# Hybrid encoder layer: memory tokens' norm, keys and values beside the differential branch's output pass, memory queries and attention in slots of one tile

### Which function is being tuned?

```python
mk, mv = jnp.split(_rms(mem, mem_norm[l]) @ mem_w_kv[l], 2, axis=-1)
mq = _rms(mq.reshape(B, S, MEM_HEADS, MEM_DH), mem_q_norm[l])
mk = _rms(mk.reshape(B, M, MEM_HEADS, MEM_DH), mem_k_norm[l])
mo = _mem_attention(mq, mk, mv.reshape(B, M, MEM_HEADS, MEM_DH))
mem_out = mo.reshape(B, S, MEM_Q_W) @ mem_w_o[l]

g = jax.nn.sigmoid(gates + b_gate[l]).reshape(B, S, N_BRANCHES, D_MODEL)
merged = g[:, :, 0] * ret_out + g[:, :, 1] * diff_out + g[:, :, 2] * mem_out
```

### What does the change do?

The work on the memory tokens moves out of the memory stage. Their loads are issued by SP in front of the differential branch's output pass; norm, transposes, key and value projections and the norm of the keys are put behind chosen units of that pass on PE, ACT and DVE (`mem_early_*`), and the loads of key and value weights alternate with those of the pass in the list.

The norm of a key or query row is another sequence: ACT copies the raw row from PSUM, POOL squares it, DVE sums and makes the mean, POOL takes the inverse root (power -0.5), DVE scales the row. There is no gain multiply per row: the gains of query and key are multiplied with each other once and go into the keys as they are copied out of their transposes.

Query projection and attention share one loop of 40 slots. Slot i projects tile i, transposes the row of tile i-3, and does scores or sums and values of one attention unit. The transposed queries are kept for two blocks of 512 tokens, not for 2048; there are three buffers for raw rows and for scaled rows; one exponential covers both halves of the memory tokens.

```diff
+            if a == 2:
+                mem_early_pe(pe, K, u)
...
+def mem_kv_pe(pe, K, i):
+    g, mt = divmod(i, 2)
+    key = K.wplan[("m", "kv", g)]
+    wv = K.slots[key[0]][:, :].rearrange("p (k n) -> p k n", k=8)
+    if mt == 0:
+        pe.wait_ge(*sem_at(K, key))
...
+    for k in range(8):
+        ins = pe.matmul(K.ps[6 + mt], K.MNT[:, k, mt * 128:(mt + 1) * 128], wv[:, k, :], start=k == 0, stop=k == 7)
+    ins.then_inc(K.m_kv, 1)
+
+
+def mem_turn_pe(pe, K, n):
+    bank = 4 + n % 2 if n < 4 else 2
+    pe.wait_ge(K.m_nrm, n + 1)
...
+    for j in range(4):
+        ins = pe.transpose(K.psb[bank][:, j * 128:(j + 1) * 128], K.mQB[n % 3][:, j * 128:(j + 1) * 128], K.ident[:])
+    ins.then_inc(K.m_qtr, 1)
+
+
+def mem_early_pe(pe, K, u):
+    if u in (4, 5):
+        mt = u - 4
+        pe.wait_ge(K.m_xn, mt + 1)
+        for k in range(8):
+            ins = pe.transpose(K.psb[4 + mt][:, k * 128:(k + 1) * 128], K.mXN[mt][:, k * 128:(k + 1) * 128], K.ident[:])
+        ins.then_inc(K.m_tr, 1)
+    kv = {10: 0, 11: 1, 18: 2, 19: 3, 24: 4, 25: 5, 28: 6, 29: 7}
+    if u in kv:
+        mem_kv_pe(pe, K, kv[u])
+    turn = {15: 0, 16: 1, 23: 2, 24: 3}
+    if u in turn:
+        mem_turn_pe(pe, K, turn[u])
+
+
+def mem_raw_act(act, K, n):
...
+        act.wait_ge(K.m_q, n - 3)
+        if n >= 7:
+            act.wait_ge(K.m_nrm, n - 2)
+        dst, src = K.mRAW[(n - 4) % 3], K.ps[n % 2]
+    act.activation(dst, src, AF.Copy).then_inc(K.m_raw, 1)
+
+
+def mem_early_act(act, K, u):
+    if u in (0, 1):
+        act.wait_ge(K.s_mem[u], 16)
+        act.activation(K.mXN[u], K.mWK[u], AF.Square, scale=D ** -0.5, accum_out=K.small[:, 24 + u:25 + u]).then_inc(K.m_ss, 1)
...
+    raw = {11: 0, 12: 1, 19: 2, 20: 3}
...
+    val = {25: 0, 26: 1, 29: 2, 30: 3}
...
+def mem_mean_dve(dve, K, n):
+    dve.wait_ge(K.m_sqr, n + 1)
+    if n >= 2:
+        dve.wait_ge(K.m_nrm, n - 1)
+    dve.reduce_sum(mem_ms(K, n), K.mSQ[n % 2].rearrange("p (g d) -> p g d", g=2), AX.X).then_inc(K.m_red, 1)
+    dve.wait_ge(K.m_red, n + 1)
+    dve.tensor_scalar(mem_ms(K, n), mem_ms(K, n), 1.0 / 256.0, EPS, ALU.mult, ALU.add).then_inc(K.m_var, 1)
+
+
+def mem_scale_dve(dve, K, n):
+    dve.wait_ge(K.m_pow, n + 1)
...
+    dve.tensor_tensor(K.mQB[n % 3].rearrange("p (g d) -> p g d", g=2), mem_row(K, n).rearrange("p (g d) -> p g d", g=2),
+                      mem_ms(K, n).to_broadcast([128, 2, 256]), ALU.mult).then_inc(K.m_nrm, 1)
...
+    mean = {13: 0, 14: 1, 21: 2, 22: 3}
...
+    scale = {14: 0, 15: 1, 22: 2, 23: 3}
...
+def mem_square_pool(pool, K, n, behind):
+    pool.wait_ge(*behind)
+    pool.wait_ge(K.m_raw, n + 1)
+    if n >= 2:
+        pool.wait_ge(K.m_red, n - 1)
+    pool.tensor_tensor(K.mSQ[n % 2], mem_row(K, n), mem_row(K, n), ALU.mult).then_inc(K.m_sqr, 1)
+
+
+def mem_power_pool(pool, K, n, behind):
+    pool.wait_ge(*behind)
+    pool.wait_ge(K.m_var, n + 1)
+    pool.tensor_tensor(mem_ms(K, n), mem_ms(K, n), K.neghalf[:, 0:2], ALU.pow).then_inc(K.m_pow, 1)
...
+    load(pool, K, ("m", "kv", 2))
+    mem_square_pool(pool, K, 2, (K.m_pow, 2))
+    mem_square_pool(pool, K, 3, (K.m_sqr, 3))
+    mem_power_pool(pool, K, 2, (K.m_sqr, 4))
+    mem_power_pool(pool, K, 3, (K.m_pow, 3))
+    load(pool, K, ("a", 2, 6))
...
+    for i in range(33):
+        if i < 32:
+            mem_square_pool(pool, K, 4 + i, (K.m_sqr, 5) if i == 1 else (K.m_pow, 4 if i == 0 else 3 + i))
+        if i > 0:
+            mem_power_pool(pool, K, 3 + i, (K.m_sqr, 5 + i if i < 32 else 36))
+        if i == 20:
+            load(pool, K, ("a", 3, 2))
+    load(pool, K, ("a", 3, 3))
...
 def mem_pe(pe, K):
...
+    for i in range(40):
+        if i < 32:
+            half, t = divmod(i, 16)
...
+            if i >= 2:
+                pe.wait_ge(K.m_raw, 4 + i - 1)
+            for k in range(8):
+                ins = pe.matmul(ps[i % 2], K.HT[:, k, t * 128:(t + 1) * 128], wv[:, k, :], start=k == 0, stop=k == 7)
+            ins.then_inc(K.m_q, 1)
+        if 3 <= i < 35:
+            mem_turn_pe(pe, K, 4 + i - 3)
+        what, a = mem_step(i)
...
 def mem_dve(dve, K):
...
+    for i in range(1, 41):
+        if 2 <= i < 34:
+            mem_scale_dve(dve, K, 4 + i - 2)
+        if i <= 32:
+            mem_mean_dve(dve, K, 4 + i - 1)
+        what, a = mem_step(i - 1)
+        if what == "values":
...
+            dve.wait_ge(K.m_rcp, a + 1)
+            dve.wait_ge(K.m_pv, a + 1)
             for c in range(2):
...
-    mid += [("a", 2, dc) for dc in range(8)]
-    mid += [("m", "kv", i) for i in range(4)] + [("m", "q", i) for i in range(2)]
+    mid += [("a", 2, dc) for dc in range(4)]
+    mid += [("m", "kv", 0), ("a", 2, 4), ("m", "kv", 1), ("a", 2, 5), ("m", "kv", 2), ("a", 2, 6), ("m", "kv", 3), ("a", 2, 7)]
+    mid += [("m", "q", i) for i in range(2)]
...
-            for i in range(2, 5):
+            for i in range(2, 4):
                 barrier(sp, K, i)
             mem_sp(sp, K)
-            barrier(sp, K, 5)
+            for i in range(4, 6):
+                barrier(sp, K, i)
```

More of the change, by code:

```diff
@@ L588, in apply_act @@
             dtab_act(act, K, u)
+        if a == 2:
+            mem_early_act(act, K, u)
 def apply_dve(dve, K, a):
@@ L615, in apply_dve @@
             second(u - 1)
+        if a == 2:
+            mem_early_dve(dve, K, u)
     if a > 1:
@@ L1619, in proj, with mem_step, mem_unit @@
+def mem_step(i):
+    if i < 8:
+        return None, None
+    m, r = divmod(i - 8, 4)
+    return ("scores", "values")[r % 2], 2 * m + r // 2
+def mem_unit(a):
+    m, hh = divmod(a, 2)
+    return m // 4, hh, m % 4
+def mem_pe(pe, K):
+    ps = K.ps
+    for i in range(40):
+        if i < 32:
+            half, t = divmod(i, 16)
+            key = K.wplan[("m", "q", half)]
+            wv = K.slots[key[0]][:, :].rearrange("p (k n) -> p k n", k=8)
             if t == 0:
                 pe.wait_ge(*sem_at(K, key))
-                pe.wait_ge(K.m_mv, 4)
@@ new lines, in mem_pe @@
+            if i >= 2:
[6 more added lines that the diff above has]
+        what, a = mem_step(i)
+        if what is None:
+            continue
+        half, hh, qb = mem_unit(a)
+        h = half * 2 + hh
+        if what == "scores":
+            if hh == 0:
+                pe.wait_ge(K.m_qc, 4 + 4 * (a // 2 + 1))
+            if a == 0:
+                pe.wait_ge(K.m_qc, 8)
+            else:
+                pe.wait_ge(K.m_exp, a)
+            for mt in range(2):
+                for c in range(2):
+                    ins = pe.matmul(ps[3 + mt], K.MKT[:, h * 2 + c, mt * 128:(mt + 1) * 128], K.MQT[(a // 2) % 2][:, hh * 2 + c, :],
+                                    start=c == 0, stop=c == 1)
+            ins.then_inc(K.m_sc, 1)
+        else:
+            pe.wait_ge(K.m_exp, a + 1)
+            if a == 0:
+                pe.wait_ge(K.m_mv, 4)
+            else:
+                pe.wait_ge(K.m_ln, a)
+            for mt in range(2):
+                ins = pe.matmul(ps[7], K.ones[:], K.PTm[:, mt, :], start=mt == 0, stop=mt == 1)
+            ins.then_inc(K.m_sum, 1)
+            if a > 0:
+                pe.wait_ge(K.m_out, 2 * a)
+            for c in range(2):
+                for mt in range(2):
+                    ins = pe.matmul(ps[5 + c], K.MV[:, mt, h * 256 + c * 128:h * 256 + (c + 1) * 128], K.PTm[:, mt, :],
+                                    start=mt == 0, stop=mt == 1)
+            ins.then_inc(K.m_pv, 1)
```

341 lines of the change are left out of this document (127 added, 214 removed).

### Where does the old version spend its time?

The page is one execution under the profiler, slowest core; times in us unless marked ns, Lnnn a source line. Parts: engine busy times, 40 slices in busy tenths (PEclk is TensorE's granted clock), DMA queues, the critical chain, the costliest instruction groups (busy, mean ns, idle before and its releaser), DMA issues.

```text
span 2914.7 us, 46491 instructions; the slowest of 8 cores (2897.6 to 2914.7 us)
## 1 busy us (share of the span) xinstructions
PE 2566.0 (88%) x15473; PEld 1300.3 (45%) x15664; DVE 1387.0 (48%) x2781; ACT 965.8 (33%) x1515; POOL 443.0 (15%) x605
## 2 busy tenths in 40 slices
...
DMA packets 87205, 116.52 MB, mean 40 GB/s; under 512 B 2880, under 2 KB 77632, under 8 KB 86976
## 3 DMA queue, kind: packets, MB, share of 16 engines
...
## 4 chain that ended last, share of the span: by engine, by line
PE 81%; DVE 7%; issue 4%; DMA 3%; ACT 3%; POOL 1%; DVEq 0%; ACTq 0%; another core or an unknown queue 0%; POOLq 0%; SPq 0%
PE ps L310 10%; PE ps L303 10%; PE ps L326 10%; PE ps L574 8%; PE ps L829 8%; PE ps L568 6%; PE ps L1275 5%; PE ps L824 4%; PE ps L1178 3%; PE ps L1246 3%; PE ps L652 2%; PE ps L1194 2%; PE ps L1272 2%; PE ps L1273 2%; DMA sb_slot<-ffn_u 2%
## 5 line engine op out<-in xcount | busy, mean ns | idle before, releaser
L368 ACT ACTIVATE sb_arena<-ps 128x512 f32<-128x512 f32 x176 | 104.8, 596 | 762.3 <-PE ps L303 762.3
L399 DVE TENSOR_TENSOR sb_arena<-sb_arena,ps 128x512 bf16<-128x512 f32 x176 | 121.0, 688 | 484.8 <-PE ps L310 476.7
L1360 ACT ACTIVATE sb_X<-ps 128x1024 bf16<-128x1024 f32 (+1 forms) x288 | 274.8, 976 | 187.8 <-PE ps L1246 186.6
L829 PE MATMUL ps<-sb_slot,sb_HT 128*128 128x512 bf16 x998 | 242.1, 382 | 16.4 <-ACT sb_arena L920 7.7
L310 PE MATMUL ps<-sb_HT,sb_slot 128*128 128x512 bf16 x883 | 214.0, 384 | 16.5 <-DMA sb_slot<-ffn_u 15.8
L326 PE MATMUL ps<-sb_slot,sb_arena 128*128 128x512 bf16 x937 | 216.5, 383 | 8.5 <-DVE sb_X L406 6.6
L406 DVE SCALAR_TENSOR_TENSOR sb_X<-ps,sb_X 128x512 f32<-128x512 f32 x288 | 193.7, 688 | 30.8 <-PE ps L326 24.7
L1275 PE MATMUL ps<-sb_X 128*128 128x130 bf16 x1920 | 180.4, 230 | 19.8 <-DVE sb_arena L1448 18.8
L303 PE MATMUL ps<-sb_HT,sb_slot 128*128 128x512 bf16 x752 | 185.3, 388 | 11.3 <-DMA sb_slot<-ffn_g 5.2
L568 PE MATMUL ps<-sb_HT,sb_slot 128*128 128x512 bf16 x750 | 183.7, 385 | 6.6 <-DVEq L181 3.2
L574 PE MATMUL ps<-sb_arena,sb_slot 128*128 128x512 bf16 x753 | 182.5, 383 | 0.8
...
## 6 DMA issues: line engine op xcount, KB each, us to landing
...
sb_slot<-app_w POOLq DMA_DIRECT2D x16, 512.0 KB, 5.4
y<-sb_X SPq DMA_DIRECT2D x16, 512.0 KB, 2.8
sb_slot<-ffn_d POOLq DMA_DIRECT2D x7, 1024.0 KB, 15.2
sb_slot<-ffn_u POOLq DMA_DIRECT2D x6, 1024.0 KB, 12.7
...
```

The costliest lines, as they stand in the source:

```text
L399: dve.tensor_tensor(K.AT[b % 2][:, c, :], K.SG[cnt % 2], K.ps[2 + cnt % 2], ALU.mult).then_inc(K.f_mul, 1)
L829: ins = pe.matmul(ps[bank], K.HT[:, k, ts_], w[:, k, :], start=k == 0, stop=k == 7)
L1360: act.activation(K.PT[s_ % 3][:, :, 0:n], K.ps2[s_ % 2][:, :, 0:n], AF.Exp, scale=0.125).then_inc(K.d_exp, 1)
```

### How fast was the old version?

| | us |
|---|---|
| three runs | 2914.27, 2976.92, 2975.94 |
| median | 2975.94 |
| the profiled execution | 2916.42 |
| its span, slowest core (core 4) | 2914.7 |
| spans of the eight cores | 2897.6 to 2914.7 |
| PE busy in the span | 2566.0 (88%) |
| DVE, ACT, POOL busy | 1387.0 (48%), 965.8 (33%), 443.0 (15%) |

### What did the forecast say?

PE was taken to bound the passes, and the wait for a row's norm the memory stage. From the profiled 2916.4 us, +15.6, +6.9 and -162.4 gave 2777 us, in a range of 2745 to 2850.

### What happened to the run time?

Run time went down by 4.7%.

The changed kernel takes 2774.26, 2775.53 and 2781.35 us against 2911.82 and 2914.27 before; disturbed runs, which take some per cent longer (3043.51 here, at a granted clock of 0.85 to 0.91; 2975.94 and 2976.92 before), are left out here and below. The ratio is 0.9533, 95% interval 0.9501 to 0.9565: faster by 4.7%. The profiled execution took 2775.53 us (span 2773.9, core 5), 140.9 less than the profiled one of before; 2777 was predicted, in a range of 2745 to 2850.

A forecast was written before the change was run, and what follows sets the result against it.

The forecast's parts named there:

- Memory tokens into the pass: Output pass: 64 projection matmuls and 32 transposes join PE's full stretch, +15.6 us; ACT's and DVE's share is hidden.
- a sign of being wrong: Output pass: the prediction is wrong if PE waits for more than one load; one wait of about 5 us was expected.
- Loads behind POOL's norm: Output pass, unit 24: weights issued behind POOL's fourth inverse root; PE stands 5.2 us, then slow matmuls +1.7, 6.9 in all.
- Slots: Memory stage: projection, turn and attention share slots, 3.15 us a row, 31 rows 97.7; stage 120.9 instead of 283.3 us.
- The other loop, by DVE's mean: Slots: the loop of root, scale, next mean and next root takes 2.6 us a row before any collision.
- scale first: Slots, collision: DVE's scale begins before POOL's square, which starts 0.87 after the root; the loop takes 2.9 us.
- square first: Slots, collision: POOL's square begins before DVE's scale, which waits until 1.40 after the root; the loop takes 3.8 us.
- The end: Stage's end: three attention units not covered by projections, 10.7 us, and 2.3 from the last matmul.
- B: Rival, slots: the square wins every collision, a row costs 3.8 us, +20 us, 2797 us; chance 0.22.
- E: Rival, slots: three rows in flight collapse into one through POOL's fixed order, 9.0 us a row, 2958 us, slower; chance 0.03.
- D: Rival, slots: PE's granted clock falls to 1.2 GHz throughout, 6.06 us a slot, +90 us, 2867 us; chance 0.04.
- C: Rival: PE alone paces the slots (3.7 us less), unit 24's load lands in time (6.9 less), 2766 us; chance 0.13.

### Why was the prediction right, and where a step of it failed?

**What bounds the kernel.** It held: PE full in the passes but for waits on loads, a chain of short steps in the memory stage. Unrolling that chain is where the time came from, and the run without overlap shows it.

**Memory tokens into the pass.** +15.6 us of PE work was forecast. Of the 26.4 by which the pass grew, 7.41 + 0.42 are waits on loads and 6.02 - 3.45 = 2.57 slow matmuls; 16.0 are left for the work. The tokens' other steps are covered. One of its loads isn't: "issued more than two units ahead of use" was right for the second group of key weights, but PE waited 0.42 us for it in unit 18 (at 1927.65), and 0.8 to 2.2 on the slowest core of seven other runs. The load was issued at 1916.52, so it took 11.1 us to land, not the 8.4 of the earlier trace rows. With the wait at unit 24 that makes two loads that PE waits for in the pass, which the prediction had named as a sign of being wrong: on this step it was.

**Loads behind POOL's norm.** This is the term that was mis-sized: 6.9 forecast, 10.0 measured, on the slowest core. The mechanism is as told, and the run with the load moved gives back 10.0. POOL's last root and the load behind it:

```profile
1947.62 1.04 POOL L1738 TENSOR_TENSOR sb_small<-sb_small,sb_neghalf 128x2 f32<-128x2 f32 x1 [2.74 <-DVE sb_small L1682]
...
1948.62 0.84 POOL L549 DMA_DIRECT2D sb_slot<-app_w  x1
```

The fourth root lasted 1.04 us (0.73 taken), as DVE's scale of the row before (1947.41 to 1948.10) ran when it began, so that a typical core waits 5.5 to 5.8 instead of 5.2; the load on the slowest core landed after 7.54 us (5.4 taken from the median of the earlier trace rows); and the slow matmuls cost 2.57 (1.7). The upper bound of 10 just held it, but not for its reason: the two loads of 8.4 us were issued at 1916.52 and 1918.24, 30 us ahead of this one.

**Slots.** The start came out (2.44 for 2.4). The first turn's 7.81 for 7.8 is luck: the list counts a second projection (1.73), which isn't in the first row's chain, and leaves out reduction and mean, which took 1.76 with their hop (2000.08 to 2001.84). 31 rows took 92.4 us (2003.90 to 2096.34), 2.98 each, against 97.7 at 3.15: over-sized by 5.3. Three stretches make it up: the first rows, without attention, paced by the loop at 2.66; the steady slots at PE's 3.05, its pure 3.03; and the last three, 2.70 in the mean, in which no projection is left. The reason given for staying near PE's pace, that the next square isn't yet due, is what the trace and the run with half the projection show: it shields the scale. In the steady slots it is the mean's multiply-add that is hit, which the prediction had not named, and the turns have no wait on the scale there. Of the two cases of the collision, scale first was put at 2.9 and square first at 3.8; the runs show 2.66 and 3.56. The paths were right and the sizes too large: square and root went in at 1.13 and 0.73, means that hold stretched ones, where undisturbed they take 1.04 and 0.69, and a square that starts behind the scale ended 0.90 after it, not a whole square later. The other loop, by DVE's mean, put at 2.6, lies close behind: with the square halved the first rows come 2.57 apart.

**The end.** 14.6 us after the last turn against 13.0: PE waits 1.43 to 1.46 for each exponential, and some matmuls ran at half clock (four scores at 2096.34 took 1.82, others 1.02). The misses nearly cancel, so that 2775.5 for 2777 is in part luck: -5.3 and +1.6 in the stage, +3.1 for the load, +0.4 each for the pass's work and the key weights, -1.3 elsewhere, -1.1 in all.

**Rivals.** B (3.8 a row) and E (9.0) are excluded by the turns, D by a clock of 1.00 in the slots. C had half: PE paces the steady slots, but the load isn't in time. The forecast had put the next bound, the loop with a collision of either sort in turn, at 3.35. The run with half the projection shows it at 3.11, 2% from PE's 3.05, so a cheaper projection alone wins next to nothing.
